# One 4 MB weight load, the 28th expert's down weights, issued as five DMAs

**Profiler page.** The page is one execution under the profiler, slowest core; times in us unless marked ns, Lnnn a source line. Parts: engine busy times, 40 slices in busy tenths (PEclk is TensorE's granted clock), DMA queues, the critical chain, the costliest instruction groups (busy, mean ns, idle before and its releaser), DMA issues.

```text
span 1188.9 us, 14487 instructions
## 1 busy us (share of the span) xinstructions
PE 1163.1 (98%) x6348; PEld 599.2 (50%) x6348; DVE 341.1 (29%) x662; ACT 260.2 (22%) x433; POOL 14.5 (1%) x27
## 2 busy tenths in 40 slices
PE   9999999999999999999999999999999999999987
PEld 9997999997343333333334333333333333333322
DVE  6687886573111110101011210101010101010102
ACT  6647667444101001000001010000000000001002
POOL 2000000101000000000000000000000000000000
PEclk9999999999999999999999999999999999999999
DMA  9955545789999999999999999999999999999996
GB/s 315 288 203 190 190 157 188 250 316 332 425 429 425 428 427 434 426 432 432 429 431 428 431 429 431 431 427 431 432 427 431 431 427 432 428 426 427 427 425 265
DMA packets 70933, 449.76 MB, mean 378 GB/s; under 512 B 6922, under 2 KB 44114, under 8 KB 49748
## 3 DMA queue, kind: packets, MB, share of 16 engines
q1 hardware_dynamic: 70736, 448.76, 92.3%
q10 hardware_dynamic: 132, 0.04, 0.0%
HBM read 447.73 MB, written 1.05 MB: 377 GB/s over the span
## 4 chain that ended last, share of the span: by engine, by line
PE 73%; DMA 26%; DVE 0%; ACT 0%; ACTq 0%; issue 0%; DVEq 0%
PE pj L1516 24%; DMA quad<-in_w_gate_up 19%; PE pj L1292 16%; PE gb L1546 13%; DMA pair<-in_w_gate_up 3%; DMA slot<-in_w_down 3%; PE gb L1486 2%; PE s L1553 2%; PE pt L1553 2%; PE ga L1486 2%; PE pj L1530 1%; PE pj L1263 1%; PE pj L1492 1%; PE gb L1535 1%; PE ga L1546 1%; PE s L1367 1%
## 5 line engine op out<-in xcount | busy, mean ns | idle before, releaser
L1516 PE MATMUL pj<-quad,GL 128*64 128x512 f32 x1280 | 288.5, 606 | 12.9 <-DMA quad<-in_w_gate_up 12.8
L1140 DVE TENSOR_SCALAR x_sb<-pj 128x512 f32<-128x512 f32 x32 | 22.1, 692 | 698.4 <-PE pj L1516 698.4
L1516 PEld LDWEIGHTS pj<-quad,GL 128*64 128x64 f32 x1280 | 90.6, 139 | 200.6 <-issue 176.2
L1546 PE MATMUL gb<-quad,x_sb 128*64 128x512 f32 x640 | 141.7, 595 | 0.0
L1516 PE MATMUL pj<-pair,GL 128*64 128x512 f32 x576 | 126.1, 594 | 1.6 <-DMA pair<-in_w_gate_up 1.6
L700 ACT ACTIVATE x_sb<-x_sb 128x512 f32<-128x512 f32 x32 | 20.2, 630 | 487.2 <-DVE x_sb L1140 487.2
L1292 PE MATMUL pj<-hT_hi,w_hi 128*128 128x256 f32 x424 | 121.8, 287 | 0.0
L1292 PE MATMUL pj<-hT_hi,w_lo 128*128 128x256 f32 x424 | 119.7, 282 | 0.0
L1292 PE MATMUL pj<-hT_lo,w_hi 128*128 128x256 f32 x424 | 118.0, 278 | 0.0
L821 DVE TENSOR_TENSOR w_lo<-mix,w_hi 128x1024 fp32r<-128x1024 f32 x80 | 96.2, 1243 | 35.6 <-ACT w_hi L535 35.0
L535 ACT ACTIVATE w_hi<-mix 128x2048 fp32r<-128x2048 f32 x39 | 74.7, 1916 | 70.6 <-PE pj L1292 65.7
(11 more groups left out here) (364 smaller groups left out, 1102.5 us busy)
## 6 DMA issues: line engine op xcount, KB each, us to landing
quad<-in_w_gate_up SPq DMA_DIRECT2D x40, 4096.0 KB, 37.8
quad<-in_w_down SPq DMA_DIRECT2D x20, 4096.0 KB, 39.1
pair<-in_w_gate_up SPq DMA_DIRECT2D x36, 2048.0 KB, 19.4
mix<-in_w_in SPq DMA_DIRECT2D x28, 1024.0 KB, 6.3
pair<-in_w_down SPq DMA_DIRECT2D x14, 2048.0 KB, 16.5
slot<-in_w_gate_up SPq DMA_DIRECT2D x21, 1024.0 KB, 8.0
slot<-in_w_down SPq DMA_DIRECT2D x14, 1024.0 KB, 21.3
slot<-in_w_down SPq DMA_DIRECT2D x12, 512.0 KB, 7.5
```

Of the source, the lines that this page charges most:

```text
L1140: v.tensor_scalar(gate, pj[0][:, :], LIMIT, None, ALU.min).then_inc(gate_ready, 1)
L1516: last = mm(pj[q // 2][h:h + SLOTS, :], hg[:, c, i, :], w[:, q * 512:(q + 1) * 512], start=(pair == 0 and c == 0), stop=(c == GU_CHUNKS - ...
L1546: last = mm(to[h:h + SLOTS, :], actT[:, f % 4, f // 4, :], w[:, a * D + q * 512:a * D + (q + 1) * 512], start=False, stop=(f == KT - 1))
```

**Old kernel.**

| | before |
|---|---|
| time, median of 3 runs | 1191.3 us (1191.16 to 1191.88) |
| span of the profiled execution | 1188.9 us |
| TensorE (PE) busy | 1163.1 us, 98% |
| DMA queue of the loads | 448.76 MB, 92.3% of 16 engines' span |
| chain that ended last | PE 73%, DMA 26% |
| down quads, issue to landing (median of 20) | 39.1 us |
| last down quad, the load that is changed: issued at | 1020.4 us |

**Computes.**

```python
for e in range(N_EXPERTS):                       # 32
    gu = t @ w_gate_up[e] + b_gate_up[e]         # 1024 x 2048 float32, 8 MB
    gate = jnp.minimum(gu[:, :D_FF], SWIGLU_LIMIT)
    up = jnp.clip(gu[:, D_FF:], -SWIGLU_LIMIT, SWIGLU_LIMIT)
    glu = gate * jax.nn.sigmoid(SWIGLU_ALPHA * gate)
    y = ((up + 1.0) * glu) @ w_down[e] + b_down[e]   # 1024 x 1024 float32, 4 MB
    out = out + combine[:, e:e + 1] * y
```

**Modification.** The last quad of down weights is issued as five DMAs, one for partitions 0 to 95 and four for 8 partitions each, all on the same queue and counted on the same semaphore. `TOTAL` counts five completions for it. All other loads, their order and their waits stay.

```diff
+UNEVEN = LOADS.index((QUAD_TO - 4, 4, next(p for h, n, p in LOADS if h == QUAD_TO - 4)))
+UNEVEN_PARTS = [slice(0, 96)] + [slice(p, p + 8) for p in range(96, P, 8)]
...
-    TOTAL[_p] += 2 if _i in BY_HALVES or _i in FIRST_AGAIN else 1
+    TOTAL[_p] += len(UNEVEN_PARTS) if _i == UNEVEN else 2 if _i in BY_HALVES or _i in FIRST_AGAIN else 1
...
                 to = {1: slot, 2: pairs, 4: quads}[n][p]
-                if n < 4 or c < GU_CHUNKS:
+                if load == UNEVEN:
+                    src = w_down[bass.ds(e, 1), :, :].rearrange("e (m p i) n -> p (e m) (i n)", m=2, p=P)
+                    for part in UNEVEN_PARTS:
+                        sp.dma_start(to[part, :].rearrange("p (m x) -> p m x", m=2), src[part]).then_inc(loaded[p], 16)
+                elif n < 4 or c < GU_CHUNKS:
                     sp.dma_start(to[:, :], load_src(e, c, n)).then_inc(loaded[p], 16)
                 else:
                     sp.dma_start(to[:, :].rearrange("p (m x) -> p m x", m=2),
```

**Estimate beforehand.** From about 300 us on, weight loads on sixteen DMA engines at 427 GB/s were taken to set the pace, so the last landings count. Sum: 1191.3 - 2.4 = 1188.9 us, range 1187.9 to 1191.7.

**Outcome.** New time over old: 1.0212, so slower.

The change makes the kernel slower: 1216.87 us (1215.09 to 1219.3, 4 runs) against 1191.3 us, a ratio of 1.0212 with a 95% interval of 1.0199 to 1.0225. That is 25.6 us for a load of 4 MB that takes under 10 us at the usual 427 GB/s.

What follows compares the result with a forecast made beforehand.

Steps and rivals of the forecast that it cites:

- At 427/16 = 26.7 GB/s, 64 KB is 2.45 us: Last quad's down load: 64 KB shifted between engines makes eight run 2.45 us earlier and eight 2.45 us later.
- If the lagging half is the one relieved: End of the stream: the half with some 5.5 us more queued lands 2.45 us earlier, the other still ends before it.
- The eight engines that get more are those that lag already: Rival, end of the stream: every later landing is 2.45 us late, giving 1193.7 us; chance of slower 0.17.
- Issuing four more DMAs costs little: Issue of the changed down load: four more DMAs cost little, as loads land some 40 us after issue.

**Why the prediction was wrong.**

**The main cause.** In this stream, a load cut so that each DMA covers only a contiguous part of the 128 partitions is written at about half the rate, and it slows the other loads in flight with it. It is the partitions written that do it: cut into partitions 0 to 63 and 64 to 127, with equal bytes for all engines, the kernel took 1207.25 us; cut into two DMAs of the same size that read the same rows, but write the even and the odd partitions, it took 1191.47 us, the time of the kernel before. In the changed kernel the DMA engines were fully busy (share 0.99) for 40 us at 179 GB/s, where the kernel before moves 424: 23 us of transfer lost, of the 27.4 us by which that execution was longer (25.6 us by the medians). Why writing part of the partitions is slow was not taken further: engines that meet at the same partitions, or fewer ways into them for the part as a whole, both fit these two runs. The interleaved write was run for halves only; that the parts of 96, 32 and 8 are slow for the same reason is inferred from their like rates.

The Trainium skill ("SBUF — State Buffer", section "Door 1: The DMA port swizzle") states that partitions 0 to 63 reach only eight of sixteen ports, as far as 0 to 31 do, and puts the limit of eight ports at about 218 GB/s. The row of the run cut at partition 64, 221 GB/s over 32 us, is close to it, though some 3 of its 7 MB were other loads. The statement is on partitions 0 to 63, and 96 partitions lie on both sides of that cut, so it does not by itself give the 211 GB/s of the parts of 96 and 32. The same section was there to be used, and would have given a rival with the right sign.

**"At 427/16 = 26.7 GB/s, 64 KB is 2.45 us": the step that failed.** The forecast moved 64 KB from each lagging engine to one that is ahead. Its sum priced these bytes at the rate of a load over all 128 partitions, took that rate as the engine's own, whichever partitions it writes, and put what the cut does to other loads at nothing. The rate is not the engine's own: with 96 and 32 partitions, equal bytes and no small part, the kernel took 1208.53 us, and 211 GB/s over 36 us. That is 17.2 of the 25.6 us, seven times the gain that was forecast.

**The small parts add the rest.** With the change's sizes and every fourth partition for each small part, so that a part no longer goes to eight neighbours, it took 1213.49 us: crowding into neighbours is worth 3.4 us. The remaining 1213.49 - 1208.53 = 5.0 us come with small parts on eight engines; whether by their bytes, their number or their partitions was not separated. Number or size alone can cost something: two parts of 16 partitions in place of the one of 32, with equal bytes, took 1211.75 us, 3.2 us more. Reading every fourth row in place of neighbouring ones changed nothing that shows (1218.37 us, 2 runs).

**"If the lagging half is the one relieved": the condition came true, by luck, and the gain did not.** The forecast saw half of the engines lag at the end of the stream and left open which. Before, the DMA share stays near 0.5 for over 5 us at the end of the stream. With equal bytes (96 and 32 partitions) it still does, 0.53 and 0.49, though the slow stretch was there too. In the runs with four 8-partition parts the plateau is gone. Each of these parts added 8 packets, where a DMA more that all sixteen engines share added 16; so eight engines took the extra bytes and, as the plateau went, those that had been ahead. But in each run with four 8-partition parts two engines come out of the slow stretch behind all others, and a load lands with its slowest engine: in the changed kernel the load that releases TensorE last had fourteen of its sixteen completions by 1191.3 us and the last at 1197.5. With 96 and 32 partitions no engine lags so: of the same load the last three came at 1188.9, 1189.7 and 1190.2 us. Why these two, no run asked. The 2.4 us that the relief should give was never seen by itself, as no run moved the bytes without the slow writes, nor was it tested that TensorE, with waits of 1.6 and 0.3 us on record, could follow by 2.4 us.

**"The eight engines that get more are those that lag already", at 1193.7 us, was the wrong rival.** It is of the same kind as the forecast, bytes at a fixed rate. A rival that changes the rate was missing, and so the range ended 25 us below the result.

**"Issuing four more DMAs costs little" held, as far as it was run.** One more DMA, with the two parts written to even and odd partitions, cost 0.3 us, within the interval, and the five are issued in 1.8 us in all. Four more without slow writes were not run.

**Why 4 MB should slow 40 us of stream** is supported by the trace, but no run tests it: the two halves of the engines come to the load some 5 us apart, so each has its turn of writing where the other half writes its ordinary loads. The untouched gate and up load just ahead in the queue, for which TensorE waited 9.0 us, fits this: its first seven completions came at 1043.1 to 1045.5 us, about as before (1043.4 to 1044.7), its last eight at 1052.2 to 1056.6 us, where the kernel before has 1048.1 to 1050.4. The half that was still on it lost time once the other half had gone on to the changed load.

**What to carry to other kernels.**

Cut a load so that each DMA still writes across all 128 partitions; in this stream DMAs over contiguous parts of them halved the rate of everything in flight, however evenly the bytes were spread over the engines. Interleaved partitions kept the rate in the one run that had them; it read neighbouring rows, so its weights stand in another order, and the matching read of every other row was not run. A cut by columns was not run for this load, but the kernel before issues its last down load as two column halves, and their 4 KB packets took 0.159 us each, 25.8 GB/s an engine, near the usual 26.7. When DMA engines read as fully busy but the GB/s of the stretch is low, look at where they write before counting bytes. And price a rebalancing by a run of the shape that does it, not by the rate of the shape that it replaces: here a 2.4 us idea cost 25.6 us.

**What was unexpected of the hardware.**

The rate came out near one half, 211 to 221 GB/s, for parts of 96 and 32 and of 64 and 64 partitions alike. With four 8-partition parts it fell further, to 146 GB/s over 10 us (1060 to 1070) in the changed kernel, to 177 where the parts read every fourth row, and to 193 where they also write every fourth partition. The DMA share shows none of it, 0.97 to 1.07 all through in the changed kernel. And over some 870 us of full streaming the engines drift apart with equal bytes: in the kernel before the sixteen completions of a load lie within 1.0 us at 300 us and 7.0 us apart at 1170 us, and half of the engines end 5 to 6 us behind the other half. What makes them slower no run here asked.
